# Other places for forming and loading sixteen sets of weight sums, and two products moved behind a block of the next stage

## The edit

The places at which sets are formed and loaded are now two lists. Sets 0 to 3 are formed at column groups 4, 6, 8 and 10 instead of 5, 7, 8 and 10, and set 4, which had column group 11, goes to oc 0; the eight sets 4 to 11 go to oc 0 to 7, sets 12 and 13 behind f1 groups 9 and 23 instead of 4 and 19, and sets 14 and 15 to pairs 4 and 8 instead of 3 and 7. In stage a a set is loaded two places behind the formation of the set whose buffer it takes. Loads 0 and 1 stay at the end of the opening. In f1, product P1 of pair 0 goes ahead of the last plain group (with its copy on ACT), and P4 and P3 of the last pair go behind the first quarter (q = 0) of f2's first block M4. The body of the product loop becomes a function, `half_product`, and is not otherwise changed.

```diff
-PRE_A = {5: 0, 7: 1, 8: 2, 10: 3, 11: 4}
-PRE_Y = {oc: 5 + oc for oc in range(7)}
-PRE_F = {4: 12, 19: 13}
-PRE_BEAT = {3: 14, 7: 15}
+PRE_A = {4: 0, 6: 1, 8: 2, 10: 3}
+PRE_Y = {oc: 4 + oc for oc in range(8)}
+PRE_F = {9: 12, 23: 13}
+PRE_BEAT = {4: 14, 8: 15}
+RAW_A = {6: 2, 8: 3, 10: 4}
+RAW_Y = {oc: 5 + oc for oc in range(7)}
+RAW_F = {0: 12, 16: 13}
+RAW_PAIR = {1: 14, 5: 15}
...
 # PE, stage_f1
+                        if n == 2 * N_CONV - 2:
+                            half_product(st, "P1", 0)
+                    for kind, n in W_SEQ[1:-2]:
+                        half_product(st, kind, n)
 # PE, stage_f2
+                                if (m, q) == ("M4", 0):
+                                    for kind, n in W_SEQ[-2:]:
+                                        half_product(st, kind, n)
 # ACT, stage_f1
+                        if n % (2 * N_CONV) == 2 * N_CONV - 1:
+                            copy(0, 0, copy1, 0, "P1", None)
...
-                        if b < N_PAIR:
+                        if 0 < b < N_PAIR:
                             copy(0, b, copy1, b % 2, "P1", ("C11", b - 1))
 # POOL
-                            if st == 0 and PRE_A.get(a, 0):
-                                load_raw(PRE_A[a] + 1)
+                            if st == 0 and a in RAW_A:
+                                load_raw(RAW_A[a])
...
-                        if st == 0 and (name, half) == ("ga", 1) and PRE_Y.get(oc, N_EARLY) + 1 < N_EARLY:
-                            load_raw(PRE_Y[oc] + 1)
-                    if st == 0:
-                        load_raw(12)
+                        if st == 0 and (name, half) == ("ga", 1) and oc in RAW_Y:
+                            load_raw(RAW_Y[oc])
...
-                        if st == 0 and f1_no(0, fc, half) in (13, 23):
-                            load_raw(13 if f1_no(0, fc, half) == 13 else 14)
+                        if st == 0 and f1_no(0, fc, half) in RAW_F:
+                            load_raw(RAW_F[f1_no(0, fc, half)])
...
-                        if st == 0 and n == 4:
-                            load_raw(15)
+                        if st == 0 and n in RAW_PAIR:
+                            load_raw(RAW_PAIR[n])
```

More of the change, by code:

```diff
@@ L678, in stage_o, with half_product @@
                         i.then_inc(pe_o, 1)
+                def half_product(st, kind, n):
+                    ib = W_PLAN["F1"][N_CONV // 2 + n]
+                    W, S = block(st, ib), Ss[n % 2]
+                    x, y, z = n % 2, 2 + n % 2, 4 + n % 2
+                    lo, hi = slice(0, 512), slice(512, 1024)
+                    if kind == "P1":
+                        slot_ready(st, ib)
+                        e.wait_ge(*((a_u, squared_no(st, "C21", n - 2) + 1) if n >= 2 else (a_relu, f1_no(st, N_CONV - 8 + x, 1) + 1)))
+                        parts = [(W[:, k, 0:128], x1T[:, k, lo]) for k in range(4)]
+                    elif kind == "P2":
+                        e.wait_ge(*((d_u, added_no(st, "C11", n - 2) + 1) if n >= 2 else (a_relu, f1_no(st, N_CONV - 8 + z, 1) + 1)))
+                        parts = [(W[:, 4 + k, 0:128], x1T[:, 4 + k, lo]) for k in range(4)]
+                    elif kind == "P6":
+                        e.wait_ge(a_copy, copy_no(st, 0, n) + 1)
+                        e.wait_ge(d_S, (st * N_PAIR + n) * 4 + 4)
+                        e.wait_ge(d_T, st * 4 + 4)
+                        parts = [(S[:, 1, k, :], Ts[1][:, k, :]) for k in range(4)]
+                    elif kind == "P7":
+                        e.wait_ge(a_copy, copy_no(st, 1, n) + 1)
+                        parts = [(S[:, 2, k, :], Ts[2][:, k, :]) for k in range(4)]
+                    elif kind == "P4":
+                        e.wait_ge(a_copy, copy_no(st, 2, n) + 1)
+                        parts = [(W[:, 4 + k, 128:256], Ts[3][:, k, :]) for k in range(4)]
+                    elif kind == "P5":
+                        e.wait_ge(*((d_u, added_no(st, "C12", n - 2) + 1) if n >= 2 else (a_relu, f1_no(st, N_CONV - 8 + y, 1) + 1)))
+                        parts = [(S[:, 0, k, :], Ts[0][:, k, :]) for k in range(4)]
+                    else:
+                        e.wait_ge(d_u, added_no(st, "C22", n) + 1)
+                        parts = [(S[:, 3, k, :], x1T[:, 4 + k, hi]) for k in range(4)]
+                    onto = kind in ("P6", "P7", "P4", "P3")
+                    bank = {"P2": z, "P5": y, "P3": y}.get(kind, x)
+                    for k, (l, r) in enumerate(parts):
+                        i = e.matmul(ps[:, bank, :], lhsT=l, rhs=r, start=k == 0 and not onto, stop=k == 3, skip_group_check=onto)
+                    i.then_inc(pe_w, 1)
@@ L694, in stage_f1 @@
                         group(n % 8, [(W[:, kc, (fc % 2) * 128:(fc % 2 + 1) * 128], x1T[:, kc, half * 512:(half + 1) * 512]) for kc in range(8)], pe_f1)
[L695 to L728, removed]
@@ L933, in stage_f1, with copy @@
                 def stage_f1(st):
+                    def copy(i, n, out, bank, product, reader):
+                        e.wait_ge(pe_w, w_no(st, product, n) + 1)
+                        if reader is not None and reader[1] >= 0:
+                            e.wait_ge(d_u, added_no(st, *reader) + 1)
+                        e.activation(out=out, in_=ps[:, bank, :], func=AF.Copy).then_inc(a_copy, 1)
                     for fc, half in f1_steps():
                         n = f1_no(st, fc, half)
+                        if n % (2 * N_CONV) == 2 * N_CONV - 1:
+                            copy(0, 0, copy1, 0, "P1", None)
                         e.wait_ge(pe_f1, n + 1)
@@ L941, in stage_f1 @@
                         e.activation(out=t2[n % 4][:], in_=ps[:, n % 8, :], func=AF.Relu).then_inc(a_relu, 1)
[L943 to L947, removed]
                     def relu(kind, n, u, source):
@@ L1395, in load_raw @@
                 def load_raw(k):
-                    if k > 15:
-                        return
                     at, earlier = pre_buffer(k)
```

## The program it belongs to

```python
p = x @ w_in                      # columns: B_A | C_A | H_A | U_B | V_B | GATE_A | GATE_B
a = B_A * conv3(C_A * H_A)        # centred depthwise convolution, width 1536
b = gelu(U_B) * (W_s LN(gelu(V_B)) + b_s)      # per chunk of 128 tokens, per head
mix = (sigmoid(GATE_A) * (a @ w_pa) + sigmoid(GATE_B) * (b @ w_pb)) @ w_o
x1 = LN1(alpha * x + mix)
x2 = LN2(alpha * x1 + relu(x1 @ w_ff1)**2 @ w_ff2)     # 1024 -> 4096 -> 1024
```

## The kernel as it stood

| | |
|---|---|
| median of three runs | 1121.56 us |
| profiled execution: its own time | 1121.02 us |
| profiled execution: span of the slowest core | 1119.3 us |
| spans of the eight cores | 1114.2 to 1119.3 us |
| PE busy | 1084.9 us (97%) |
| DVE busy | 639.1 us (57%) |
| ACT busy | 350.3 us (31%) |
| POOL busy | 154.8 us (14%) |
| chain that ended last, by engine | PE 89%, DMA 6%, DVE 2%, the rest 1% or less each |

### One profiled run, no edit

The page is one execution under the profiler, slowest core; times in us unless marked ns, Lnnn a source line. Parts: engine busy times, 40 slices in busy tenths (PEclk is TensorE's granted clock), DMA queues, the critical chain, the costliest instruction groups (busy, mean ns, idle before and its releaser), DMA issues.

```text
span 1119.3 us, 16410 instructions; the slowest of 8 cores (1114.2 to 1119.3 us)
## 1 busy us (share of the span) xinstructions
PE 1084.9 (97%) x5472; PEld 524.0 (47%) x5472; DVE 639.1 (57%) x987; ACT 350.3 (31%) x611; POOL 154.8 (14%) x256
## 2 busy tenths in 40 slices
PE   8999995999999999999999999999999999999996
PEld 3455552544444444344455555554444444444443
DVE  2855562643336978685636645562222488767666
ACT  2233421221112447700332334222111243781032
POOL 4411210111103210020001012000000131001000
PEclk9999996999999999999999999999999999999998
DMA  9996598999968495499698448633345535427472
GB/s 149 147 174 123 82 192 178 134 161 167 155 132 141 71 149 105 109 235 216 186 165 159 107 110 165 146 71 58 63 84 94 104 57 99 100 78 147 134 204 78
DMA packets 71745, 146.35 MB, mean 131 GB/s; under 512 B 21872, under 2 KB 41840, under 8 KB 71152
## 3 DMA queue, kind: packets, MB, share of 16 engines
q0 software_dynamic: 31632, 88.09, 49.5%
q1 hardware_dynamic: 40032, 57.22, 18.5%
HBM read 210.30 MB, written 18.87 MB: 205 GB/s over the span
## 4 chain that ended last, share of the span: by engine, by line
PE 89%; DMA 6%; DVE 2%; issue 1%; ACT 1%; POOL 1%; DVEq 0%; SPq 0%; ACTq 0%; POOLq 0%
PE ps L413 50%; PE ps L762 17%; PE ps L727 9%; PE ps L677 5%; PE ps L587 5%; DMA scratch<-rep 3%; DMA ring<-wblk 2%; DMA ring<-wfirst 2%; PE ps L519 1%; PE ps L427 1%; PE ps L613 0%; POOL ring L1372 0%; POOL regR L1376 0%; DVE t L1240 0%; ACT t L950 0%
## 5 line engine op out<-in xcount | busy, mean ns | idle before, releaser
L413 PE MATMUL ps<-regR,ring 128*128 128x512 bf16 (+1 forms) x2432 | 474.4, 352 | 14.2 <-DMA ring<-wblk 14.1
L413 PEld LDWEIGHTS ps<-regR,ring 128*128 128x128 bf16 x2432 | 236.2, 98 | 233.4 <-issue 17.8
L413 PE MATMUL ps<-regP,ring 128*128 128x512 bf16 x640 | 144.0, 379 | 0.0
L762 PE MATMUL ps<-ring,regP 128*128 128x512 bf16 (+1 forms) x656 | 139.2, 374 | 0.0
L1166 DVE TENSOR_TENSOR t<-ps,t 128x512 f32<-128x512 f32 x64 | 44.1, 691 | 159.3 <-ACT t L921 159.3
L1390 POOL DMA_DIRECT2D ring<-wblk x112 | 60.7, 548 | 401.4 <-PE ps L413 336.0
L921 ACT ACTIVATE t<-ps,colv 128x512 f32<-128x512 f32 x64 | 43.8, 687 | 189.9 <-PE ps L413 189.9
L762 PEld LDWEIGHTS ps<-ring,regP 128*128 128x128 bf16 x656 | 64.2, 98 | 74.2
L413 PEld LDWEIGHTS ps<-regP,ring 128*128 128x128 bf16 x640 | 62.5, 98 | 75.8 <-issue 0.7
L1285 DVE SCALAR_TENSOR_TENSOR regQ<-regQ,ps 128x512 f32<-128x512 f32 (+1 forms) x82 | 52.6, 678 | 64.5 <-PE ps L762 64.4
L727 PE MATMUL ps<-bigW,t 128*128 128x512 bf16 x240 | 58.6, 379 | 1.8 <-ACT t L947 1.1
(11 more groups left out here) (119 smaller groups left out, 1114.4 us busy)
## 6 DMA issues: line engine op xcount, KB each, us to landing
ring<-wblk POOLq DMA_DIRECT2D x96, 512.0 KB, 9.7
ring<-scratch SPq DMA_DIRECT2D x40, 512.0 KB, 6.1
bigW<-wbig POOLq DMA_DIRECT2D x4, 2048.0 KB, 23.3
regQ<-x SPq DMA_DIRECT2D x16, 512.0 KB, 24.1
ring<-w2q POOLq DMA_DIRECT2D x16, 512.0 KB, 6.9
y<-regQ SPq DMA_DIRECT2D x15, 512.0 KB, 6.4
ring<-wblk POOLq DMA_DIRECT2D x16, 384.0 KB, 7.9
rep<-w2q POOLq DMA_DIRECT2D x10, 512.0 KB, 12.6
```

The costliest lines, as they stand in the source:

```text
L413: i = e.matmul(ps[:, bank, o:o + n], lhsT=l, rhs=r, start=k == 0, stop=k == len(pairs) - 1)
L762: return e.matmul(ps[:, bank, 0:n], lhsT=left(q, k, slice(t * 128, (t + 1) * 128)), rhs=W[:, k, c:c + n], start=q == 0 and k == 0 and not ...
```

## A guess before measuring

TensorE was taken to bound the kernel. Gains of 17.8 us (15.8 and about 2) stood against 18.9 us lost in stage a and 2 us for set 13: about 3 us slower, 1124.5 us, range 1117 to 1131.

## On the chip

The edit cost 1.1% of the run time.

The changed kernel takes 1133.8 us (median; 1131.8 to 1134.9), against 1121.7 us for the kernel before (four runs): a ratio of 1.0107 with a 95% interval of 1.0086 to 1.0127. It is slower by some 12 us.

A forecast was written before the change was run, and what follows sets the result against it.

The forecast's parts named there:

- The gain: Stage a, first half: GpSimd's 29.54 us wait for a store and TensorE's 14.05 us idle vanish, about 15.8 us gained.
- The loss in stage a: Set 0 behind column group 4: VectorE waits for its raw load, TensorE loses 17.2 us plus 1.7 us, 18.9 us.
- the forecast's way to the other side: Stage a: set 0's load lands early, at about 80 us; some 8 us lost instead of 17, time about 1115 us.
- The start of the pairs: Set 13, formed behind f1's very last plain group, delays VectorE's first sums of the pairs: 2 us more.
- the later sets: End of f1: only set 13's forming was priced, as a delay to the pairs' first sums, 2 us.
- The sum: Whole kernel: 18.9 us lost against 17.8 us gained, 2 us more for set 13; about 3 us slower, 1124.5 us.
- The moved products: Last pair's P4 and P3 fill 0.89 us in each half, early P1 a little more: about 2 us gained.

## Afterwards

### Why the forecast had the direction and missed the size

The forecast was 1124.5 us, 3 us slower, within 1117 to 1131 us. Measured were 1133.8 us, some 12 us slower.

**The main cause of the outcome.** The change gains some 14 us and loses more than that at two places. With set 0 formed at column group 5 again and sets 13 to 15 formed where they were, the kernel took 1107.2 us, 14.2 us less than the kernel before: that is what is left of the change, above all the vanished wait for a ring load in stage a. Set 0 at column group 4 costs 16.1 us (putting it back alone gave 1117.7 us), and the late places of sets 13 to 15 cost 8.2 us (putting them back alone gave 1125.5 us; with set 0 put back as well they cost 10.5 us).

**The gain: right.** The forecast let the 14.05 us wait for a ring load vanish and added what TensorE loses at its lower clock behind it, 15.8 us together. In the changed kernel the wait is 2.1 us at most on any core, where it was 11.4 to 14.1 us. The load that GpSimd had waited 29.54 us to issue was set 3's, not set 2's as the forecast said, and its place did not change: the store of set 1, whose buffer it takes, is issued at 121.3 us instead of 130.3 us, because set 1 is formed a column group earlier, and lands 15.2 us later instead of 29.3 (slowest core of each kernel). No run moved set 1 alone.

**The loss in stage a: right, and nearly in size.** The forecast said that VectorE, which forms set 0 right behind column group 4, would wait there for a raw load issued no earlier than before, and that TensorE would stand still behind it for 17.2 us, and lose 1.7 us at the lower pace. Measured were 14.0 to 16.2 us of idle time (15.5 us on the core whose rows gave the 17.2); on the slowest core the eight matmuls behind it took 2.44 us where the eight ahead took 1.32, and sixteen more 4.11 instead of 3.62 us, 1.6 us lost. The whole is the 16.1 us of the run with set 0 put back. Set 0's load landed 30.1 to 32.3 us after its issue, much as before (30.3 to 33.3 us); the forecast's way to the other side, a landing at 80 us, did not happen.

**The start of the pairs: right, and nearly in size.** Set 13 behind the very last plain group was put at 2 us. TensorE waited 2.70 us there, against 0.91 us with sets 13 to 15 put back, and its next four matmuls took 1.87 us instead of 1.02: 2.6 us more.

**The step that failed: the later sets were priced by VectorE's time alone.** The sum counted set 13's forming and nothing for set 15, which is formed a pair later. But the SyncE queue works in list order too: the first weight load of M4, the block with which f2 begins, needs nothing of set 15 but stands behind set 15's store, which waits for the forming. The store slipped from 462 to 471 us, the load landed at 483 us, and TensorE waited 5.6 to 8.9 us before M4, and on the slowest core needed 6.41 us instead of 3.62 for the 16 matmuls behind it. The sum put this stop at nothing. In the kernel before, TensorE came to M4 12.0 us after the load was issued; now it comes 3.2 us after it. Of these 8.8 us the later forming took 6.2 and the moved products 2.6, for with sets 13 to 15 put back TensorE came 9.4 us after it. With the queue's order alone changed, so that M4's first three loads go ahead of that store, the wait before M4 vanished on all cores and the time fell to 1128.3 us. The gap between 1124.5 and 1133.8 us, 9.3 us, adds up from the runs so: the later sets cost 8.2 us where the sum had 2, what is left of the change gained 14.2 us where it had 17.8, set 0 cost 16.1 us where it had 18.9, and the two delays together cost 2.3 us more than the sum of the two. The timeline before showed the danger: the load went out 0.6 us behind the store at 462.4 us and TensorE came to M4 at 475.0 us, and of these 12 us the load needed 5.7 to 11.5 us, by core, to land.

**The moved products: too high.** Product P1 of the first pair of f1, put ahead, and P4 and P3 of the last, put behind M4's first quarter, were together put at about 2 us. In the second half, which forms no sets, the pairs and M4's first quarter show the 0.89 us before the last pair's P4 filled, and 0.91 us idle behind the early P1: P1 went ahead, but the sum that its followers wait for did not come sooner. Of equal work, the pairs took 62.2 us before (949.57 to 1011.78 us) and 61.6 us after (961.02 to 1027.77 us, less 1.73 us for the plain group and 3.45 us for M4's quarter that now lie in between), 0.6 us gained in that half. Their other effect was not seen: TensorE comes to M4 2.6 us sooner after the first load's issue, 1.7 us for eight matmuls and 0.9 us for the filled stop, and with sets 13 to 15 put back seven cores still waited there for 0.6 to 2.3 us.

### What to carry to other kernels

When work that feeds a store is moved later, read the list of the queue that issues the store: everything behind it is moved too, related or not, and the slack that counts is that of the first load behind it. Before giving an in-order engine work that needs a transfer, compare the place not with the transfer's issue but with its landing in the trace; an engine that is only half busy, when it waits there, stops the one that is full if the freeing of that one's banks stands behind the wait. Count the distance between a store and the load that needs its buffer in microseconds of the trace and not in places of the program. Where one change removes a wait and shifts several places, time the shifts one by one: here the useful part was worth 14 us and was buried under two others.

### What the runs showed of the hardware that was not expected

Loads of 512 KB landed after very different times. A raw set took 30.2 us behind the opening's loads, 7.6 us when issued at 120.31 us, and 29.8 us when issued at 143.54 us; a load for M2 took 27.7 us beside the loads from scratch and of the next tokens. The Trainium skill, "DMA: Bandwidth & Descriptors", section "Issuing engines are not separate DMA queues", says that transfers started by different engines end up on the same 16 DMA engines and interleave. The trace agrees: where five loads on the SyncE queue went out later, among loads of GpSimd, four of the latter landed after 13.6 to 27.7 us instead of 8.5 to 10.6 us on one core, and TensorE waited 4.2 us for them there; no run tested this alone.

A stop of TensorE cost more than its length. Behind the 8.86 us before M4, sixteen matmuls took 6.41 us where the same sixteen took 3.62 us in the second half, so 2.8 us on top, at a granted clock of 0.55 between 483 and 490 us; behind the 14.15 us in stage a it was 1.6 us. Behind the 2.70 us at the start of the pairs the granted clock was 0.50, the lower of two levels, and the rows show it as 0.43 us from one matmul of 512 columns to the next (four in 1.87 us), against 0.22 us at full clock (four in 1.02 us). The Trainium skill, "TensorE: Matmul & The Clock Gate", part 1, describes the lower level as the default that activity releases; these rows agree, in that the matmuls right behind each stop ran slower.
